# Laying out a two-layer encoder's instruction order again: other durations, scores ahead of value products, product chains in quarters

**Profile.** The page is one execution under the profiler, slowest core; times in us unless marked ns, Lnnn a source line. Parts: engine busy times, 40 slices in busy tenths (PEclk is TensorE's granted clock), DMA queues, the critical chain, the costliest instruction groups (busy, mean ns, idle before and its releaser), DMA issues.

```text
span 4312.8 us, 71780 instructions; the slowest of 8 cores (4280.3 to 4312.8 us)
## 1 busy us (share of the span) xinstructions
PE 3873.6 (90%) x24982; PEld 2167.2 (50%) x24982; DVE 1773.6 (41%) x2702; ACT 2048.7 (48%) x3712; POOL 1198.8 (28%) x1183
## 2 busy tenths in 40 slices
PE   6996999888887777999999989888787999999998
PEld 3552344444333344666666655444444566666666
DVE  2552355455535433322232226777665222232222
ACT  2434766667666743322232225777775322233223
POOL 2000245454545533000100012554555101100010
PEclk8998999999988988999999999999898999999999
DMA  9667321111133345111112163212238611111110
GB/s 166 181 209 104 96 75 58 60 60 51 60 63 72 54 72 104 52 52 43 40 38 67 34 116 74 74 38 74 73 77 132 108 54 45 38 37 53 52 34 28
DMA packets 312084, 314.10 MB, mean 73 GB/s; under 512 B 25900, under 2 KB 279992, under 8 KB 310200
## 3 DMA queue, kind: packets, MB, share of 16 engines
q1 hardware_dynamic: 178504, 222.58, 16.3%
q0 software_dynamic: 133232, 86.92, 15.9%
HBM read 276.45 MB, written 119.94 MB: 92 GB/s over the span
## 4 chain that ended last, share of the span: by engine, by line
PE 74%; ACT 7%; DMA 7%; DVE 6%; issue 4%; POOL 3%; SPq 0%; DVEq 0%; ACTq 0%; POOLq 0%; another core or an unknown queue 0%
PE ps L894 43%; PE ps L1202 14%; ACT big L1432 4%; PE ps L1279 3%; PE ps L1073 3%; PE ps L1045 2%; PE ps L1075 2%; PE ps L1326 1%; PE ps L1288 1%; DVE big L1883 1%; DMA big<-win 1%; DVE big L1878 1%; DMA big<-fu 1%; DVE big L1931 1%; DMA cv_d<-big 1%
## 5 line engine op out<-in xcount | busy, mean ns | idle before, releaser
L894 PE MATMUL ps<-big 128*128 128x384 bf16 (+5 forms) x13224 | 2187.1, 323 | 98.7 <-DVE big L2016 26.4
L894 PEld LDWEIGHTS ps<-big 128*128 128x128 bf16 x13224 | 1248.9, 99 | 938.7 <-issue 200.4
L1432 ACT ACTIVATE big<-ps,big 128x512 bf16<-128x512 f32 (+3 forms) x1152 | 678.3, 648 | 250.7 <-PE ps L1045 163.2
L1202 PE MATMUL ps<-big 128*128 128x384 bf16 (+1 forms) x3872 | 625.0, 324 | 0.0
L1950 DVE TENSOR_TENSOR big<-ps,big 128x384 bf16<-128x384 f32 (+1 forms) x484 | 263.9, 551 | 828.2 <-PE ps L894 728.3
L1529 ACT ACTIVATE big<-ps 128x384 f32<-128x384 f32 (+1 forms) x484 | 233.1, 483 | 713.5 <-PE ps L894 677.4
L1202 PEld LDWEIGHTS ps<-big 128*128 128x128 bf16 x3872 | 379.4, 98 | 241.8 <-issue 0.5
L1538 ACT ACTIVATE big<-big 128x384 f32<-128x384 f32 (+1 forms) x352 | 172.3, 513 | 657.6 <-DVE big L1911 573.8
L1911 DVE SCALAR_TENSOR_TENSOR big<-big,ps 128x384 f32<-128x384 f32 (+1 forms) x352 | 188.1, 545 | 589.6 <-PE ps L1202 527.4
L2205 POOL TENSOR_TENSOR big<-big 128x384 bf16<-128x384 f32 (+1 forms) x176 | 178.3, 1017 | 791.1 <-DVE big L1911 789.5
L2245 POOL DMA_DIRECT2D big<-x x33 | 30.4, 920 | 1040.4 <-PE ps L894 1019.1
(11 more groups left out here) (223 smaller groups left out, 3574.2 us busy)
## 6 DMA issues: line engine op xcount, KB each, us to landing
big<-x SPq DMA_DIRECT2D x30, 1536.0 KB, 7.3
x<-big SPq DMA_DIRECT2D x20, 1536.0 KB, 6.4
big<-x POOLq DMA_DIRECT2D x30, 768.0 KB, 7.7
big<-xp SPq DMA_DIRECT2D x32, 512.0 KB, 4.8
x_d<-big SPq DMA_DIRECT2D x32, 512.0 KB, 5.4
big<-x_d SPq DMA_DIRECT2D x32, 512.0 KB, 5.5
x<-big SPq DMA_DIRECT2D x16, 1024.0 KB, 5.2
yp<-big SPq DMA_DIRECT2D x64, 256.0 KB, 2.0
```

The source lines that it names most:

```text
L894: i = mm(out, lhsT=lhs(kc), rhs=rhs(kc), start=(kc == first), stop=(kc == last))
L1202: last = mm(ps[:, 0:n], lhsT=dw(l, m // 2)[:, kc, (m % 2) * 128:(m % 2) * 128 + 128], rhs=HT[:, kc, 0:n], start=(kc == 0), stop=(kc == 21))
L1432: run(out=Pb[g % 4][:, e_, qlo:512], in_=bank(('s', g, e_))[:, qlo:512], func=AF.Exp, bias=biasb[t % 2][:, b, h:h + 1], scale=0.125).then_ ...
```

**Timings so far.**

| | before |
|---|---|
| time, median of 3 runs | 4314.7 us (4307.82 to 4405.16) |
| time of the profiled execution | 4314.37 us |
| span of its slowest core (core 3) | 4312.8 us |
| TensorE (PE) busy | 3873.6 us, 90% of the span |
| ScalarE (ACT) busy | 2048.7 us, 48% |
| VectorE (DVE) busy | 1773.6 us, 41% |
| GpSimd (POOL) busy | 1198.8 us, 28% |
| PE busy from 0 to 100 us | 60.2 us |
| PE busy from 300 to 400 us | 67.8 us |
| PE busy from 1800 to 2400 us (first FFN) | 600.0 us |
| mean granted TensorE clock of that core | 0.951 |

**Computes.**

```python
D_MODEL = 1024; SEQ = 4096; DEC_SEQ = 64; PAST_LEN = 1024
FOX_HEADS = 8; FOX_HEAD_DIM = 64; CONV_DIM = 512; MEM_LEN = 256; MEM_HEADS = 4; MEM_HEAD_DIM = 128
D_FF = 2816; GMLP_CHUNK = 128; GMLP_GROUPS = 8

def fox_attention_prompt(q, k, v, logf):
    scale = FOX_HEAD_DIM ** -0.5
    c_t = jnp.swapaxes(jnp.cumsum(logf, axis=1), 1, 2)
    ...
        s = jnp.einsum('bqhd,bkhd->bhqk', qb, k, preferred_element_type=jnp.float32) * scale
        s = s + (cq[..., :, None] - c_t[..., None, :])
        s = jnp.where(kpos[None, :] <= qpos[:, None], s, -jnp.inf)
        p = jax.nn.softmax(s, axis=-1)
        return jnp.einsum('bhqk,bkhd->bqhd', p.astype(v.dtype), v)

# layer 0, token mixer
q, k, v, logf, pre, bg = even_projections(yp, w_in_even[e], b_forget[e])
att = fox_attention_prompt(q, k, v, logf)
conv = bg * causal_short_conv(hist, conv_w[e])
mix_p = jnp.concatenate([att, conv], axis=-1) @ w_out_even[e]
# layer 1, token mixer
u, vn = gmlp_gate_inputs(yp, w_in_odd[o], b_in_odd[o], gmlp_norm_g[o], gmlp_norm_b[o])
mix_p = (u * gmlp_spatial_prompt(vn, gmlp_w_s[o], gmlp_b_s[o])) @ w_out_odd[o]
# both layers
yp = post_norm(yp, mix_p, ln_g[layer, 0], ln_b[layer, 0])
yp = post_norm(yp, memory_attention(yp, mk, mv, mem_w_q[layer], mem_w_o[layer]), ln_g[layer, 1], ln_b[layer, 1])
yp = post_norm(yp, swiglu(yp, ffn_w_gate[layer], ffn_w_up[layer], ffn_w_down[layer]), ln_g[layer, 2], ln_b[layer, 2])
```

**Patch.** The arithmetic stays the same. The change edits target times, assumed durations and dependencies of the `add` calls, and the programs where they need it:

- Score products get a target time 20 us ahead of their exponentials, value products 12.5 us ahead; the durations assumed for both products grow, that for the exponential shrinks by 0.06 us.
- The eight-matmul chains of q, k and v, and the double chains of `pwo` and `pmq`, are four entries in TensorE's order instead of two.
- The pieces' target times come from a table over the tiles (`PIECE_IN`); attention's assumed start goes from 275 to 300 us and its tiles' spans grow.
- Four of the weight blocks (6 to 9) are issued at once; the others, and the sample's key and value caches, after x's fourth subtile has landed. The sample's history loads stand as an operation of their own.
- The loads of `wout0` and `mq0` wait for the end of attention's tile 0 and for the second head pair of its tile 1.
- Around the start of gMLP, the load of the spatial weights is assumed to take longer, and the products that need it, and those for the memory keys, follow two value products.

```diff
@@ -205,10 +205,12 @@
 LAST_STEP = {(t, c): g for g, (t, c, b) in enumerate(STEPS)}
 PIECES = [(4096, 64)] + [(p * 256, 256) for p in range(16)]
 LASTP = len(PIECES) - 1
-ATT_AT = 275.0
+ATT_AT = 300.0
 EARLY = (0, SMP, 1)
-SPAN_OF = [24.0 * (t + 1) + 12 for t in range(NTILE)]
+SPAN_OF = [26.0 * (t + 1) + 14 for t in range(NTILE)]
 STARTS = [ATT_AT + sum(SPAN_OF[:t]) for t in range(NTILE + 1)]
+PIECE_IN = [1.4, 2.3, 3.0, 3.5, 4.0, 4.5, 5.0, 5.4, 5.8, 6.2, 6.55, 6.9, 7.2, 7.5, 7.75, 8.02, 8.02]
+piece_at = lambda p: STARTS[int(PIECE_IN[p])] + (PIECE_IN[p] % 1) * SPAN_OF[min(7, int(PIECE_IN[p]))]
 LOC0 = [8, 9, 10, 0, 4, 1, 5, 2, 6, 3, 7]
 
 
...
@@ -228,11 +230,13 @@
     return out + (qkv_products(t) if t in EARLY else [])
 
 
-def in_halves(o, key, us, at, after, bank):
-
-    first = (key[0] + '<',) + key[1:]
-    o.add('PE', first, us / 2, at, after, banks=[bank])
-    o.add('PE', key, us / 2, at, [first])
+def in_quarters(o, key, us, at, after, bank):
+
+    last = None
+    for i in range(4):
+        part = (key[0] + '<' * (3 - i),) + key[1:]
+        o.add('PE', part, us / 4, at, after if last is None else [last], banks=[] if last else [bank])
+        last = part
 
...
@@ -244,10 +248,11 @@
 
     blocks = [6, 7, 8, 9, 10, 11, 12, 1, 2, 0]
     for i, blk in enumerate(blocks):
-        o.add('POOL', ('win0', blk), 0.9, -90 + i, [], mb=0.05 if blk == 6 else 1.05 if blk > 6 else 2.1)
-    o.add('POOL', ('kcs',), 0.9, -70, [], mb=2.1)
-    o.add('POOL', ('vcs',), 3.0, -69, [], mb=2.1)
-    o.add('SP', ('cols',), 1.5, -5, [], mb=0.1)
+        o.add('POOL', ('win0', blk), 0.9, -90 + i, [('xl', 3)] if i > 3 else [], mb=0.05 if blk == 6 else 1.05 if blk > 6 else 2.1)
+    o.add('POOL', ('kcs',), 0.9, -70, [('xl', 3)], mb=2.1)
+    o.add('POOL', ('vcs',), 3.0, -69, [('xl', 3)], mb=2.1)
+    o.add('SP', ('cols',), 3.5, -5, [], mb=0.1)
+    o.add('SP', ('hist',), 7.0, -2, [('xl', 4)], mb=0.1)
     for k in ('colsA', 'colsB'):
         o.add('PE', (k,), 0.3, -20, [('cols',)], banks=[(k,)])
         o.add('ACT', (k + 'e',), 0.4, -20, [(k,)], frees=[(k,)])
...
@@ -277,7 +282,7 @@
     o.add('ACT', ('fl', t), 0.25, at, [('fe', t)], table='exp')
     o.add('DVE', ('lf', t), 0.2, at, [('fl', t)])
     o.add('SP', ('lfo', t), 0.2, at + 3, [('lf', t)], mb=0.02)
-    o.add('PE', ('cum', t), 0.5, at + 5, [('lf', t), ('cols',)], banks=[('cum', t)])
+    o.add('PE', ('cum', t), 0.5, at + 5, [('lf', t), ('hist',)], banks=[('cum', t)])
     o.add('DVE', ('cm', t), 3.0 if t == SMP else 1.2, at + 5, [('cum', t), ('cm', prev)], frees=[('cum', t)])
...
@@ -292,7 +297,7 @@
         o.add('PE', ('h', t, cc), PE_US(8, n), a, x_done(t) + [('win0', 7 + w)], banks=[('h', t, cc)])
         o.add('ACT', ('he', t, cc), ACT_US(n), a + 1.8, [('h', t, cc), ('cgm',) + own], frees=[('h', t, cc)])
         o.add('PE', ('cg', t, cc), PE_US(8, n), a + 1.9, x_done(t) + [('win0', 8 + w)], banks=[('cg', t, cc)])
-        o.add('DVE', ('cgm', t, cc), DVE_US(n) + 0.35, a + 3.7, [('cg', t, cc), ('he', t, cc), ('cgm', prev, cc), ('cvx',) + own], frees=[('cg', t, cc)])
+        o.add('DVE', ('cgm', t, cc), DVE_US(n) + 0.35, a + 3.7, [('hist',)] * (t == SMP) + [('cg', t, cc), ('he', t, cc), ('cgm', prev, cc), ('cvx',) + own], frees=[('cg', t, cc)])
...
@@ -313,7 +318,7 @@
         for p in ('kt', 'vt'):
             k = STGIDX[p, t, s]
             a = at + gap * (3 * s + (p == 'vt'))
-            in_halves(o, (p, t, s), PE_US(8, 512), a, src + [('win0', 1 if p == 'kt' else 2)], (p, t, s))
+            in_quarters(o, (p, t, s), PE_US(8, 512), a, src + [('win0', 1 if p == 'kt' else 2)], (p, t, s))
             o.add(eng, (p + 'e', t, s), us(512), a + 1.8, [(p, t, s)] + ([('so', k - 2), ('kv', k - 2)] if k >= 2 else []), frees=[(p, t, s)])
             o.add('SP', ('so', k), 0.3, a + 2.6, [(p + 'e', t, s)], mb=0.26)
             o.add('POOL', ('kv', k), 0.65, a + 2.6, [(p + 'e', t, s)] + late + ([('kx',) + STGSEQ[k - 4][1:]] if p == 'kt' and k >= 4 else []))
...
@@ -348,29 +353,28 @@
     ends = [('cum', 7), ('cum', SMP), ('so_', 7), ('scat', 7)]
     for t in range(NTILE):
         a = STARTS[t] - 5
-        o.add('DVE', ('bias', t), 0.9, a, [('cm', 7)] + (ends + [('lfo', 7)] * t if t < 2 else [('exp', LAST_STEP[t - 2, 3], 1)]))
+        o.add('DVE', ('bias', t), 0.9, a, [('cm', 7)] + (ends + [('lfo', 7), ('exp', LAST_STEP[0, 2], 1)] * t if t < 2 else [('exp', LAST_STEP[t - 2, 3], 1)]))
         if t:
             o.add('ACT', ('fac', t), 0.25, a, [('bias', t)] + ([('scl', t - 2, 3)] if t > 2 else []), table='exp')
     for g, (t, c, b) in enumerate(STEPS):
-        at = STARTS[t] + SPAN_OF[t] * (c * (4 * t + 4) + b) / (16.0 * t + 16)
+        at = STARTS[t] + SPAN_OF[t] * (c * (4 * t + 4) + b) / (16.0 * t + 16) - 20
         d = b - 4 * t
         n = 512 - max(0, d) * 128
-        pe_t = n / 2400.0 + 0.02
         kt, blk = b // 4, b % 4
-        o.add('PE', ('S', g), pe_t + (0.3 if d >= 0 else 0.0), at, [('qe', t, c), ('kxe', kt, blk)] + ([('bias', t)] if d >= 0 else []) + ([('exp', g - 2, 1)] if g >= 2 else []),
+        o.add('PE', ('S', g), n / 2400.0 + 0.1 + (0.0 if d < 0 else 0.22 if d == 3 else 0.36), at, [('qe', t, c), ('kxe', kt, blk)] + ([('bias', t)] if d >= 0 else []) + ([('exp', g - 2, 1)] if g >= 2 else []),
               banks=[('s', g, 0), ('s', g, 1)])
         for e_ in range(2):
-            o.add('ACT', ('exp', g, e_), ACT_US(n) + 0.06, at, [('S', g), ('bias', t)] + ([('PV', g - 4)] if g >= 4 else ends), frees=[('s', g, e_)], table='exp')
-        o.add('PE', ('PV', g), 2 * pe_t, at + 1.5, [('exp', g, 1), ('exp', g, 0), ('kv', STGIDX['vt', kt, blk])] + ([('PV', g - 1)] if g else []) +
+            o.add('ACT', ('exp', g, e_), ACT_US(n), at + 20, [('S', g), ('bias', t)] + ([('PV', g - 4)] if g >= 4 else ends), frees=[('s', g, e_)], table='exp')
+        o.add('PE', ('PV', g), n / 1200.0 + 0.13, at + 7.5, [('exp', g, 1), ('exp', g, 0), ('kv', STGIDX['vt', kt, blk])] + ([('PV', g - 1)] if g else []) +
               ([('scl', t, c)] if d == 0 and t > 0 else []), banks=[('o', t, c), ('den', t, c)] if b == 0 else [])
         if d == -1:
-            o.add('DVE', ('scl', t, c), 2 * DVE_US(512), at + 1, [('PV', g), ('fac', t)])
+            o.add('DVE', ('scl', t, c), 2 * DVE_US(512), at + 21, [('PV', g), ('fac', t)])
         if d == 3:
             k = 4 * t + c
-            o.add('ACT', ('dln', t, c), ACT_US(512), at + 2, [('PV', g)] + ([('cat',) + divmod(k - 2, 4)] if k >= 2 else []), frees=[('den', t, c)], table='exp')
-            o.add('ACT', ('dex', t, c), ACT_US(512), at + 2, [('dln', t, c)], table='exp')
-            o.add('DVE', ('cat', t, c), DVE_US(512), at + 3, [('dex', t, c)] + ([('cso', k - 2)] if k >= 2 else ends), frees=[('o', t, c)])
-            o.add('SP', ('cso', k), 0.3, at + 8, [('cat', t, c)], mb=0.13)
+            o.add('ACT', ('dln', t, c), ACT_US(512), at + 22, [('PV', g)] + ([('cat',) + divmod(k - 2, 4)] if k >= 2 else []), frees=[('den', t, c)], table='exp')
+            o.add('ACT', ('dex', t, c), ACT_US(512), at + 22, [('dln', t, c)], table='exp')
+            o.add('DVE', ('cat', t, c), DVE_US(512), at + 23, [('dex', t, c)] + ([('cso', k - 2)] if k >= 2 else ends), frees=[('o', t, c)])
+            o.add('SP', ('cso', k), 0.3, at + 28, [('cat', t, c)], mb=0.13)
 
 
...
@@ -384,8 +388,8 @@
     o.add('POOL', ('mvl', 0), 0.9, at + 2, xd, mb=2.1)
     o.add('POOL', ('kmsl',), 0.9, at + 3, [('cvo', 7, 2), ('cvo', 7, 3)], mb=0.5)
     o.add('POOL', ('mvsl',), 0.9, at + 3, xs, mb=0.5)
-    o.add('POOL', ('wout0',), 1.5, at + 5, cd, mb=4.2)
-    o.add('POOL', ('mq0',), 0.9, at + 6, cd, mb=2.1)
+    o.add('POOL', ('wout0',), 1.5, at + 5, cd + [('PV', LAST_STEP[0, 3])], mb=4.2)
+    o.add('POOL', ('mq0',), 0.9, at + 6, cd + [('PV', LAST_STEP[1, 1])], mb=2.1)
     for mb in range(2):
...
@@ -421,7 +425,7 @@
 
     for p, (c0, n) in enumerate(PIECES):
         t = (p - 1) // 2
-        a = max(ATT_AT + 110 + 53 * p, STARTS[t + 1] + 4) if p else ATT_AT + 110
+        a = piece_at(p)
         if p:
...
@@ -430,7 +434,7 @@
         ln0, ln1 = ('P', p, 0), ('P', p, 1)
         pair = lambda k: 2 * PE_US(k, n)
         for j in range(4):
-            in_halves(o, ('pwo', p, j), pair(8), a + 2.5 * j, src + [('wout0',)], ('pr', ln0, j))
+            in_quarters(o, ('pwo', p, j), pair(8), a + 2.5 * j, src + [('px', p), ('wout0',)], ('pr', ln0, j))
...
@@ -438,7 +442,7 @@
         for h in range(2):
             o.add('POOL', ('xbo', p, h), n * 0.0045 + 0.12, a + 24 + 2 * h, [('paff', ln0, 4 * h + q) for q in range(4)] + [('pwo', p, j) for j in range(4)] + MEM_DONE)
         for k in range(2):
-            in_halves(o, ('pmq', p, k), pair(8), a + 27 + 2 * k, [('xbo', p, 0), ('xbo', p, 1), ('mq0',)], ('pmq', p, k))
+            in_quarters(o, ('pmq', p, k), pair(8), a + 27 + 2 * k, [('xbo', p, 0), ('xbo', p, 1), ('mq0',)], ('pmq', p, k))
...
@@ -608,17 +612,17 @@
     o.add('POOL', ('mo1',), 1.0, base + 12, [('dn', last, 5)], mb=2.1)
```

(36 more changed lines are left out.)

**Effect.** Change in run time: -4.1%.

The changed kernel takes 4136.14 us (median; 4126.29 to 4138.45) against 4307.82 to 4314.7 us for the kernel before: a ratio of 0.9589, 95% interval 0.9559 to 0.9619. The profiled execution took 4137.82 us. In some executions of any of these kernels the cores of one die or of both run at a lower granted clock and the time is some per cent longer; all times and ratios here are from executions without that, and where a profile has it on one die the other die is read.

What follows compares the result with a forecast made beforehand. It took TensorE's fixed order as the bound where the change acts: one late operand stops everything behind it. Gains of 45 + 15 + 8 + 7 + 12 - 7 = 80 us gave 4235 us, range 4150 to 4310.

Steps and rivals of the forecast that it cites:

- Waits for exponentials: In attention: half of TensorE's 87.1 us of waits for ScalarE's exponentials goes as moved products fill them, 45 us.
- The clock: Late attention: a fuller TensorE is granted more clock, rising halfway from 0.90 to 0.97 over some 600 us, 15 us.
- Chains in quarters: In attention: product chains split into quarters fit a gap of about one exponential; no size of its own.
- Loads behind the first attention tiles: Loads of wout0 and mq0 go later, so the 12.8 us wait for cmk should shrink by 8 us.
- x ahead of weights: At the front: 7 of 27.3 us of waits for x recovered, as four weight blocks still share the queues.
- The wait ahead of gMLP: Before gMLP: two value products put ahead of the 16.4 us wait for masked spatial weights recover about 12 us.
- Pieces pushed behind attention: Behind attention: pieces that start later push some 7 us of work into this stretch, a cost of 7 us.
- The rival outcome: In attention: early scores hold PSUM banks, two more pieces run behind it, 4405 us; chance 0.08 for over 2% slower.

**Why the prediction was right in direction and too small.**

It forecast 4235 us, in a range from 4150 to 4310. Measured were 4136 us, 14 us below the range. Against 4314.7 us that is 179 us won where 80 were forecast. The stretch that it named, attention, was the right one; it mis-sized the two terms for it and had none for the assumed durations.

**The main cause.** Attention, from its first to its last exponential, takes 1037.1 us instead of 1204.7 us on the slowest core. Most of this comes from three parts of the plan working together: the score products' target time 20 us ahead of their exponentials, the durations assumed for products and exponentials, and the table that deals the pieces over the tiles, with attention's start and spans. Put into the kernel before without the rest of the change, these three shortened attention from 1191 to 1065 us (mean of two cores; the whole change: 1032) and the kernel to 0.9756 of its time (0.9717 to 0.9796; the whole change: 0.9589). Each of the three taken back alone in the changed kernel lengthened attention (1032.4 us there as the mean of two cores): the old target times to 1140.1 us (the kernel to a ratio of 0.9852, 0.9831 to 0.9873), the old assumed durations to 1105.3 us (ratio about 0.975, against one run of the kernel before), the old formula for the pieces to 1107.9 us (0.9769, 0.9751 to 0.9787).

**Waits for exponentials, forecast at half of 87.1 us, 45 us.** The mechanism was right, the term was mis-sized: TensorE's waits for exponentials fell from 87.1 to 16.5 us, so 70.6 us went. And they weren't the whole idle time: from the first exponential to the FFN's first down product TensorE idled for 225.0 us before and 112.8 us after, 112 us less. The forecast priced the releaser that the table of waits names most and had no term for the rest; a wait of 16.4 us for the convolution's rows, for one, fell to 2.3 us. ScalarE idled in turn: before exponentials it had been idle for 250.7 us, 163.2 of them for score products; now it is for 155.6 us, 51.1 of them for score products and 71.6 (15.0 before) for value steps whose buffers the next exponentials need.

**The clock, forecast at 15 us.** Mis-sized by three to four times. From the first exponential to the FFN's first down product, over nearly the same matmuls (7962 and 7939), TensorE was busy for 1137.55 us at a granted clock of 0.92 and for 1080.89 us at 0.96 on the slowest cores: 57 us. The six cores whose traces hold every matmul in both kernels give 1130.5 and 1084.1 us in the mean, 46 us. The forecast let the late stretch alone rise, by half. In fact the five windows of 100 us from 600 to 1100 us rose as well: their clocks were 0.91 to 0.98 before and are 0.98 to 1.00 now. The Trainium skill says in "TensorE: Matmul & The Clock Gate", section "What's actually happening", that "the default state is throttled, and activity releases the throttle". In attention the rows agree: the windows busy for over 96 us of 100 had 0.98 to 1.00, the one at 73.69 us had 0.90. At the front one doesn't: on core 0 of the changed kernel TensorE was busy for all of the 50 us from 150 to 200 us, at 0.81.

**Chains in quarters, said to fit a gap of one exponential.** This step failed as a main reason. With halves in place of quarters the kernel took 4129.70 to 4136.73 us, ratio 0.963 (0.9613 to 0.9646), beside 0.9589 (0.9559 to 0.9619) with quarters; attention took 1040.8 us beside 1036.1 in the mean of all cores.

**Assumed durations.** The prediction had no term for them and gave no reason. That was its largest gap: the old ones put back alone lengthened attention from 1032.4 to 1105.3 us. The page before hints at why they matter. Over attention's 576 steps (the shorter ones on the diagonal among them) a score product keeps TensorE busy for 0.39 us (223.0 us / 576), the value products and row sums for 0.80 us ((235.2 + 227.1) / 576), together 1.19 us, and the two exponentials keep ScalarE busy for 1.18 us (678.3 / 576). For a full step the old plan assumed 0.23, 0.47 and 1.37 us, and so saw about 0.67 us of TensorE free beside each step's exponentials; the new one assumes 0.31, 0.56 and 1.25 us and sees 0.38 us. On the chip almost nothing is free. The exponential itself is not nearer now: two full ones take 1.36 us (median 680 ns each), close to the old 1.37; what comes nearer is the gap between the two engines. An order laid out by the old numbers puts more fillers beside a step than fit. The plans themselves say the same: with target times and table in the kernel before, the scheduler lays attention out at 1011.6 us with the old durations and at 1011.7 with the new, and the chip took 1154.4 and 1064.4 us (means of the cores). That this is how the durations act is argued from these numbers; they also move products to other PSUM banks, and no run keeps the two apart. Shown is that the pieces' table won 52 us with the new durations and lost 26 us with the old.

**Loads behind the first attention tiles, forecast at 8 us; x ahead of weights, forecast at 7 us.** Both failed. TensorE's wait for the memory tokens' keys went from 12.8 to 11.3 us on the slowest cores (in the mean of all from 7.0 to 9.0), and a wait of 11.1 us for a tile of x read back came up beside it. At the front the waits for x fell from 27.3 to 13.5 us on the slowest cores, and those for weights rose from 2.3 to 12.6 us; in the mean of all cores both together went from 29.4 to 25.5 us. Attention's start didn't move: leaving out two cores whose clock was 0.81 from 160 to 200 us, it came at 337.2 us in the mean, against 337.1 before. (The slowest core, with 349.2 us against 333.9, is one of the two.) From 0 to 100 us the DMA engines' mean busy share was 1.02 before and 1.04 after at 172 GB/s in both, which fits that what x won the weights lost; no run tested it.

**The wait ahead of gMLP, forecast at 12 us.** Right. The 16.4 us for the masked spatial weights are gone; over the eight cores that wait was 7.3 to 16.4 us, 11.3 in the mean, and none of them has it now. The stretch from the last exponential to gMLP's first addition took 14.3 us less in the mean (21.7 us between the slowest cores, 1041.7 us instead of 1063.4). In the five kernels that had this edit its mean over the cores was 1031.9 to 1041.0 us, in the five without it 1052.4 to 1065.1 us (the last on cores 4 to 7 alone); the first five share the later loads too, and no run took this edit back alone.

**Pieces pushed behind attention, forecast at -7 us.** The cost didn't come, though the work did move: between the last exponential and the FFN's first down product stood 811 matmuls instead of 710, and the stretch took 156.6 us against 157.8, with less idle time. The rival outcome, scores far ahead that hold banks and starve the pieces until the kernel takes 4405 us, didn't come either.

**What to carry to other kernels.**

Where a list scheduler fixes the order of in-order engines, its assumed durations are part of the kernel: compare the gap that the plan sees beside each step with the one in the profile, since the same placement of fillers lost 26 us with one set of durations and won 52 us with another. Keep score products well ahead of the value products that consume the exponentials: putting this back alone cost this kernel 108 us of attention. When idle time of TensorE shrinks, look for what the granted clock gives back on the busy time too. And before a difference of 15 us between two slowest cores is put down to an edit, compare the granted clock of the stretch on all cores.

**What was not expected of the hardware.**

For nearly the same matmuls of attention and the stretch behind it TensorE's busy time fell by 57 us (1137.55 to 1080.89 us, at a granted clock of 0.92 and 0.96), another half on top of the 112 us of idle time removed. So in this stretch two thirds of the gain were waits and one third was clock.

In the profiled execution of the changed kernel, whose time of 4137.82 us lies among the others, two cores of one die ran for a while at a granted clock of 0.81, neither 1.00 nor 0.50: cores 0 and 1 had 0.81 from 160 to 200 us with TensorE busy for all of the 40 us, and the other six had 0.96 to 1.00. The same shows on cores 4 and 5 of the kernel before with target times and durations changed, whose attention began at 362.4 and 364.7 us instead of 322.6 to 332.1 on the other six.
